# The second layer's query, output and feed-forward products as single float32 multiplications of 164 columns

### Which function is being tuned?

```python
for layer in range(2):
    proj = rms_norm(x, g_attn) @ w_in          # 1024 -> q, k, v of two mixers
    oa = dilated_attention(qa, ka, va)         # 8 heads of 64
    ob = window_attention(qb, kb, vb, sink)    # 8 heads of 64, 2 key heads
    x = x + concat(rms_norm(oa, on_a), rms_norm(ob, on_b)) @ w_out
    h = rms_norm(x, g_ffn)
    gate, up = split(h @ w_gate_up, 2)         # 1024 -> 2 x 2816
    x = x + (silu(gate) * up) @ w_down         # 2816 -> 1024
```

### What does the change do?

In the second layer, the units of queries, output projection, gate, up and down are no longer split. Each is loaded into one of 26 whole buffers (2 for query units) and multiplied as plain float32 by 164 unpadded float32 columns, in one instruction in the program per tile. The key and value units stay split, with two slots in place of three. Five units of the output projection are loaded while attention runs. The splits of the activations, the zero padding and the waits that went with them go. The first layer is as it was.

```diff
 def slot_of(l, n):
-    return (n % 2 if l == 0 else (0, 1, "tail")[n % 3]) if n < NIN else (n - NIN) % SLOTS
+    if l == 1:
+        return KEY_UNITS.index(n) % 2
+    return n % 2 if n < NIN else (n - NIN) % SLOTS
+WHOLE = WHOLE_FIRST + ["raw0"] + [f"raw{i}" for i in range(2, RAWS)] + [f"{part}{i}" for i in range(2, SLOTS) for part in ("hi", "lo")]
+def is_split(k):
+    l, n = divmod(k, NW)
+    return l == 0 or n in KEY_UNITS
...
+def ready(k):
+    return split_done(k) if is_split(k) else landed(k)
...
+def whole_product(out, k, right, at, first, last):
+    return pe.matmul(out, raws[raw_of(*divmod(k, NW))][:, at * P:(at + 1) * P], right, start=first, stop=last)
...
-                    sp.wait_ge(*split_done(prev))
+                    sp.wait_ge(*(split_done(prev) if is_split(prev) else used(prev)))
...
+                if l == 1:
+                    for n in range(NIN, NIN + len(WHOLE_FIRST)):
+                        load(base + n)
...
-                for k in LATE[l]:
-                    take_rest(base + k)
                 gate(0)
...
+                        if l == 1:
+                            if f >= 2:
+                                dve.wait_ge(downed.sem, downed.at(l, DOWN[l] * (f - 1)))
+                            nc.vector.tensor_tensor(a_own[:, f % 2, a, :], buf, hid_bank(l, kk, 1, w), ALU.mult).then_inc(gated.sem, 1)
+                            continue
...
-                                mm = product(hid_bank(l, kk, j, MOVED[l]), base + PLACE[name, f, a],
-                                             moved(l, (g_hi, g_lo), 0, c, i), c, c == 0, c == DC - 1)
+                                if l == 0:
+                                    mm = product(hid_bank(l, kk, j, w), base + PLACE[name, f, a],
+                                                 moved(l, (g_hi, g_lo), c, i), c, c == 0, c == DC - 1)
+                                else:
+                                    mm = whole_product(hid_bank(l, kk, j, w), base + PLACE[name, f, a], g_own[:, c, :],
+                                                       c, c == 0, c == DC - 1)
```

More of the change, by code:

```diff
@@ L65 @@
 QWIN = [(2, 322), (1, 164)]
-MOVED = [QWIN[0][1], 256]
 QS = 2
@@ L173, with raw_of, before @@
 SLOTS, RAWS = 10, 6
-def slot_of(l, n):
-    return (n % 2 if l == 0 else (0, 1, "tail")[n % 3]) if n < NIN else (n - NIN) % SLOTS
[L181 to L188, removed]
+WHOLE_FIRST = ["raw1", "hi0", "lo0", "hi1", "lo1"]
+WHOLE = WHOLE_FIRST + ["raw0"] + [f"raw{i}" for i in range(2, RAWS)] + [f"{part}{i}" for i in range(2, SLOTS) for part in ("hi", "lo")]
+KEY_UNITS = [u for u, z in enumerate(UNITS) if z[0] != "Q"]
+QUERY_UNITS = [u for u, z in enumerate(UNITS) if z[0] == "Q"]
+def is_split(k):
+    l, n = divmod(k, NW)
+    return l == 0 or n in KEY_UNITS
+def slot_of(l, n):
+    if l == 1:
+        return KEY_UNITS.index(n) % 2
+    return n % 2 if n < NIN else (n - NIN) % SLOTS
+def raw_of(l, n):
+    if l == 0:
+        return f"raw{n % 2 if n < NIN else (n - NIN) % RAWS}"
+    if n in KEY_UNITS:
+        return f"raw{KEY_UNITS.index(n) % 2}"
+    if n < NIN:
+        return ("tail_hi", "tail_lo")[QUERY_UNITS.index(n) % 2]
+    return WHOLE[(n - NIN) % len(WHOLE)]
+def before(place, units):
+    last, out = {}, {}
+    for k in units:
         at = place(*divmod(k, NW))
         prev, count = last.get(at, (None, 0))
-        out.append((prev, count))
+        out[k] = (prev, count)
         last[at] = (k, count + 1)
     return out
-SLOT_BEFORE = before(slot_of)
-RAW_BEFORE = before(lambda l, n: raw_of(n))
+SPLIT = [k for k in range(DEPTH * NW) if is_split(k)]
+NTH_SPLIT = {k: n for n, k in enumerate(SPLIT)}
+SLOT_BEFORE = before(slot_of, SPLIT)
+RAW_BEFORE = before(raw_of, range(DEPTH * NW))
 NEXT = {}
-for _k, (_prev, _) in enumerate(SLOT_BEFORE):
+for _k, (_prev, _) in SLOT_BEFORE.items():
     if _prev is not None and (_k // NW == _prev // NW or _k % NW < 2):
@@ L214 @@
     EARLY[0].setdefault((_n - NIN - 2) // 2, []).append(_n)
-    EARLY[1][_n - NIN - 2] = [_n]
 for _d in range(DC - 1):
     EARLY[0].setdefault(max(4, PIECES[0].index((_d, 1)) + 1), []).append(NIN + SLOTS + _d)
-LATE = [[NIN + SLOTS + DC - 1], list(range(NIN + SLOTS, NIN + SLOTS + DC))]
+LATE = [[NIN + SLOTS + DC - 1], []]
 FIRST_LOW = [PIECES[0].index((2, 1)) + 1, DC]
 def rest_on_vector(k):
-    return k < 2 or (k >= NW + NIN + 2 and k % 2 == 1)
-RESTS = [[k for k in range(DEPTH * NW) if rest_on_vector(k) == on] for on in (False, True)]
+    return k < 2
+RESTS = [[k for k in SPLIT if rest_on_vector(k) == on] for on in (False, True)]
 NTH_REST = {k: n for z in RESTS for n, k in enumerate(z)}
@@ L353, in trunk @@
         w_raw = [tensor(ctx, f"w_raw{i}", [P, D]) for i in range(2)]
+        raws = {}
+        lent = ExitStack()
+        for place in ("hi0", "lo0", "hi1", "lo1"):
+            raws[place] = tensor(lent, "w_whole_" + place, [P, D])[:]
+        lent.close()
         w_hi, w_lo = {}, {}
@@ L373, in trunk @@
         own_end = own_at + DC * TQ[1]
-        tail_at = own_end + MOVED[1] - TQ[1]
         h_keys = [[z[:, 0:DC * TK[l]].rearrange("p (c t) -> p c t", c=DC) for z in (h_hi, h_lo)] for l in range(DEPTH)]
-        h_own = [z[:, own_at:own_end].rearrange("p (c t) -> p c t", c=DC) for z in (h_hi, h_lo)]
-        w_hi["tail"], w_lo["tail"] = h_hi[:, tail_at:tail_at + D], h_lo[:, tail_at:tail_at + D]
+        lent = ExitStack()
+        tensor(lent, "to_own", [P, own_at])
+        h_own = tensor(lent, "h_own", [P, DC, TQ[1]])
+        raws["tail_hi"] = tensor(lent, "w_tail_hi", [P, D])[:]
+        tensor(lent, "to_tail_lo", [P, DC * COLS - own_end - D + own_at])
+        raws["tail_lo"] = tensor(lent, "w_tail_lo", [P, D])[:]
+        assert own_end + D <= DC * COLS and own_at + D <= DC * COLS
+        lent.close()
         sampled = ExitStack()
@@ L389, in trunk @@
         sampled.close()
+        lent = ExitStack()
+        g_own = tensor(lent, "g_own", [P, DC, TQ[1]])
+        lent.close()
         g_hi = tensor(ctx, "g_hi", [P, DC * TQ[0]], F32R)
@@ L431, in trunk @@
         x_rest = v[:, 1:NU].rearrange("p u k n -> p (u k n)")[:, 0:DC * REST].rearrange("p (c t) -> p c t", c=DC)
+        lent = ExitStack()
+        tensor(lent, "to_whole", [P, (RAWS - 2) * D])
+        for i in range(2, SLOTS):
+            for part in ("hi", "lo"):
+                raws[part + str(i)] = tensor(lent, f"w_whole_{part}{i}", [P, D])[:]
+        a_own = tensor(lent, "a_own", [P, 2, 2, TQ[1]])
+        lent.close()
         dense = ExitStack()
@@ L437, in trunk @@
             w_hi[i], w_lo[i] = (tensor(dense, f"w_{part}{i}", [P, D], F32R) for part in ("hi", "lo"))
+        for i in range(RAWS):
+            raws[f"raw{i}"] = w_raw[i][:]
         a_hi = tensor(dense, "a_hi", [P, 2, 2, TQ[0]], F32R)
@@ L458, in trunk @@
         met = sem("met")
-        w_in = [sem(f"w_in{i}") for i in range(RAWS)]
+        w_in = {place: sem("w_in_" + place) for place in raws}
         w_rounded = sem("w_rounded")
@@ L478, in trunk @@
         x_summed = Signal("x_summed", DC * len(XWIN[0]), 2 * (DC - 1) - LEFT)
-        own_copied = Signal("own_copied", 0, 4)
-        own_padded = Signal("own_padded", 0, 2)
-        padded = sem("padded")
+        own_copied = Signal("own_copied", 0, 2)
         x_gathered = sem("x_gathered")
@@ L521, in trunk @@
         o_normed = Signal("o_normed", *[2 * (n + 1) for n in NT])
-        g_rounded = Signal("g_rounded", *[DC * (n + 1) for n in NT])
+        g_rounded = Signal("g_rounded", DC * (NT[0] + 1), 0)
         beside = Signal("beside", *[len(z.use) for z in plan])
@@ L567, in split_done, with landed @@
             return w_split[rest_on_vector(k)], NTH_REST[k] + 1
+        def landed(k):
+            return w_in[raw_of(*divmod(k, NW))], 16 * (RAW_BEFORE[k][1] + 1)
+        def ready(k):
+            return split_done(k) if is_split(k) else landed(k)
         def arrive(eng):
@@ L599, in windows_of, with unit_banks @@
             return QWIN[l] if kind == "Q" else KWIN[l]
-        def unit_banks(l, u, moving=False):
+        def unit_banks(l, u):
             n, w = windows_of(l, UNITS[u][0])
             at = 3 * (u % 2) if l == 0 else 2 * (u % 3)
-            return ps[:, at:at + n, 0:max(w, 256) if moving else w]
+            return ps[:, at:at + n, 0:w]
         SETS = [2, 3]
@@ L638, in hid_bank, with moved @@
             return ps[:, (2 * k if l == 0 and k < 4 else 2 * (k % 2)) + j, 0:w]
-        def moved(l, flat, at, chunk, i):
-            at += chunk * TQ[l] + i * QWIN[l][1]
-            return [z[:, at:at + MOVED[l]] for z in flat]
+        def moved(l, flat, chunk, i):
+            at = chunk * TQ[l] + i * QWIN[l][1]
+            return [z[:, at:at + QWIN[l][1]] for z in flat]
         def cols(l, n):
@@ L656, in load @@
                 if prev is not None:
-                    sp.wait_ge(*split_done(prev))
-                sp.dma_start(w_raw[raw_of(n)][:], io["weights"][l, n]).then_inc(w_in[raw_of(n)], 16)
```

(104 more changed lines are left out.)

18 lines of the change are left out of this document (9 added, 9 removed).

### Where does the old version spend its time?

The page is one execution under the profiler, slowest core; times in us unless marked ns, Lnnn a source line. Parts: engine busy times, 40 slices in busy tenths (PEclk is TensorE's granted clock), DMA queues, the critical chain, the costliest instruction groups (busy, mean ns, idle before and its releaser), DMA issues. The chain is left out here.

```text
span 1414.9 us, 24046 instructions; the slowest of 8 cores (1405.3 to 1414.9 us)
## 1 busy us (share of the span) xinstructions
PE 1343.6 (95%) x9673; PEld 1286.3 (91%) x9673; DVE 688.8 (49%) x1448; ACT 532.3 (38%) x1015; POOL 522.3 (37%) x545
## 2 busy tenths in 40 slices
PE   5999999999998999999999999999998896799999
PEld 3999998888998999999999999998898676799999
DVE  3555646547773542222222222228766554666553
ACT  5333333437664442112222112115443344644441
POOL 1222227424432663234333234203545331654441
PEclk9999999999999999999999999999999997999999
DMA  6111214100005425344333441001432403655550
GB/s 216 49 64 65 69 64 146 37 18 10 11 3 187 126 89 153 119 150 137 102 123 119 120 149 60 31 1 65 134 111 79 139 2 121 206 186 190 193 179 20
DMA packets 38399, 142.98 MB, mean 101 GB/s; under 512 B 4176, under 2 KB 9424, under 8 KB 37200
## 3 DMA queue, kind: packets, MB, share of 16 engines
q1 hardware_dynamic: 34960, 117.83, 25.6%
q10 hardware_dynamic: 3328, 23.59, 5.5%
HBM read 134.15 MB, written 24.26 MB: 112 GB/s over the span
## 5 line engine op out<-in xcount | busy, mean ns | idle before, releaser
L737 POOL TENSOR_TENSOR w_lo<-w_raw,w_hi 128x1024 fp32r<-128x1024 f32 x140 | 346.7, 2491 | 615.2 <-ACT w_hi L843 615.0
L1488 PE MATMUL ps<-g_hi,w_hi 128*128 128x322 f32 (+1 forms) x1248 | 380.0, 305 | 14.6 <-POOL w_lo L737 4.5
L1488 PE MATMUL ps<-g_lo,w_hi 128*128 128x322 f32 (+1 forms) x1248 | 378.3, 303 | 0.0
L1488 PE MATMUL ps<-g_hi,w_lo 128*128 128x322 f32 (+1 forms) x1248 | 378.3, 303 | 0.0
L843 ACT ACTIVATE w_hi<-w_raw 128x1024 fp32r<-128x1024 f32 x178 | 180.9, 1049 | 229.7 <-PE ps L1488 205.7
L1488 PEld LDWEIGHTS ps<-g_hi,w_hi 128*128 128x128 f32 x1248 | 238.4, 191 | 16.2 <-issue 7.2
L1488 PEld LDWEIGHTS ps<-g_lo,w_hi 128*128 128x128 f32 x1248 | 238.8, 191 | 0.0
L1488 PEld LDWEIGHTS ps<-g_hi,w_lo 128*128 128x128 f32 x1248 | 238.4, 191 | 0.3 <-issue 0.2
L1445 DVE TENSOR_TENSOR silu<-silu,ps 128x322 f32<-128x322 f32 (+1 forms) x66 | 28.7, 436 | 309.7 <-ACT silu L1072 309.7
L1488 PE MATMUL ps<-h_hi,w_hi 128*128 128x344 f32 (+2 forms) x512 | 165.6, 323 | 0.0
L1488 PE MATMUL ps<-h_lo,w_hi 128*128 128x344 f32 (+2 forms) x512 | 159.7, 312 | 0.0
(11 more groups left out here) (182 smaller groups left out, 2133.3 us busy)
## 6 DMA issues: line engine op xcount, KB each, us to landing
w_raw<-weights SPq DMA_DIRECT2D x184, 512.0 KB, 4.2
shifted_a<-cache_a ACTq DMA_DIRECT2D x8, 2044.0 KB, 10.9
x<-x SPq DMA_DIRECT2D x4, 1288.0 KB, 9.8
k_s_sb<-k_s SPq DMA_DIRECT2D x2, 1792.0 KB, 10.8
v_out<-stage ACTq DMA_DIRECT2D x10, 322.0 KB, 2.2
k_out<-k_stage ACTq DMA_DIRECT2D x10, 322.0 KB, 2.4
v_near_sb<-v_near SPq DMA_DIRECT2D x2, 1024.0 KB, 14.7
v<-x SPq DMA_DIRECT2D x1, 1552.0 KB, 16.9
```

The lines of the kernel that those rows point to most:

```text
L737: nc.gpsimd.tensor_tensor(w_lo[slot][:], w_raw[raw_of(n)][:], w_hi[slot][:].bitcast(F32), ALU.subtract).then_inc(w_split[0], 1)
L1488: mm = pe.matmul(out, a[slot][:, at * P:(at + 1) * P], right[b], start=(first and i == 0), stop=(last and i == 2))
```

### How fast was the old version?

| What | Value |
|---|---|
| median of 3 runs | 1418.79 us |
| the profiled execution's own time | 1416.82 us |
| its span on the slowest core | 1414.9 us |
| TensorE busy (PE) | 1343.6 us, 95% |
| VectorE busy (DVE) | 688.8 us, 49% |
| ScalarE busy (ACT) | 532.3 us, 38% |
| GpSimd busy (POOL) | 522.3 us, 37% |
| moved by DMA | 142.98 MB, mean 101 GB/s |
| second layer: projection, attention, out projection and the rest begin at about | 978, 1097, 1187, 1214 us |

### What did the forecast say?

The prediction took the second layer's dense part to be bound by TensorE. It summed 38 us (592 tiles behind attention), 3 (query tiles) and about 8 (waits and clock) to 49 us saved, forecasting 1370 us, range 1357 to 1385.

### Faster or slower?

The kernel now needs 3.8% less time.

The changed kernel took 1376.59 us in the median of the first comparison (1355.91 to 1398.14, 4 executions; before 1418.20), a ratio of 0.9618 with a 95% interval of 0.9521 to 0.9715. Run again unchanged beside the later experiments it took 1359.03 us (1355.58 to 1377.00; before 1420.48), a ratio of 0.9563 with an interval of 0.9545 to 0.9580.

What follows compares the result with a forecast made beforehand.

Steps and rivals of the forecast that it cites:

- The cost of a pass: Second layer's dense tiles: plain float32 passes start 0.14 us apart; a tile costs 0.28 to 0.30 us, saving about 0.065.
- The weight load: TensorE in the second layer's dense part: loading full 128 x 128 weights, at most 0.116 us each, should not set the pace.
- The loads: Second layer's weight units: loads become the next limit but keep up, needing about 228 GB/s where the queue has moved 311.
- The way to 1505 us: Second layer's loads: units arrive one at a time, 4.5 us each, some 69 needing 310 us; slower had chance 0.04.
- The waits and the clock behind them: TensorE waits for first gate product, rounded norm and first weight rest shrink, with the lower clock following: together about 8 us.
- the query tiles: Second layer's 64 query tiles: save up to 4 us, 3 counted, since the rope chain on VectorE already stops TensorE at times.

### Why was the prediction right, and where it missed?

- **The main cause.** The kernel got faster because the multiplication of a 128 x 128 weight tile on TensorE, which sets the pace of the dense parts, went from three passes (records of the trace) of 256 columns, 0.355 us, to two passes of 164 columns, 0.278 us. At 0.139 us such a pass takes two cycles of 2.4 GHz a column. Over 592 tiles behind attention that is 45.6 of about 61 us. When the columns alone were put back to 256, with weights whole and all splits still gone, a tile took 0.43 us and the kernel 1448.96 us, 29 us slower than before. The relief of the other engines is thus not the main source. Nor is the missing padding by itself: with the three split passes kept and the padding alone taken away, a tile still took 0.336 us where the granted clock was 1.00. From the output projection on the clock was 0.50, a tile took 0.64 us, and the kernel 1579.70 us. It takes both, fewer passes and no padding.
- **The cost of a pass.** The prediction took 0.14 us from a lone pair of 164-column passes in the trace of before, and 0.28 to 0.30 us for a tile. Measured was 0.278, just under the low end. It reckoned with a saving of 0.065 us a tile; it was 0.077, which is 7 us more over 592 tiles (38 forecast, 45.6 found).
- **The weight load.** It was said not to set the pace, from passes of 64 columns at most 0.116 us apart. That held: with 256 columns in place of 164 the same float32 passes stood 0.215 us apart in place of 0.139, so the pace is the columns'.
- **The loads.** They were expected to keep up with a need of about 228 GB/s. They did: they ran ahead at 324 GB/s (1185 to 1290 us), and with half the bytes the kernel took 1356.50 us against 1359.03. The way to 1505 us, units that arrive one at a time, did not happen, as the queue had some ten loads under way at once (512 KB every 1.6 us at that rate, and 16.5 us from issue to landing).
- **The waits and the clock behind them.** Counted at 8 us. In the feed-forward, 187.4 of 194.0 us were passes before, and all of 146.8 after: 6.6 us of waits and low clock went (5 on most other cores). In the output projection and norm another 4.8 went (9.7 less 4.9), so 11 in all. Attention was 4.0 us shorter, which was not forecast, and shorter on all eight cores; the granted clock there was 0.96 against 0.90, and no run tells why.
- **The step that failed: the query tiles.** They were to bring 3 of a possible 4 us (4.9 at the measured cost), with the rotations on VectorE as the only limit. The projection got 1.8 us shorter. The rotations were not what took the rest: TensorE waited 5.7 us for them in place of 7.8. Its wait for a value stage grew from 2.1 to 7.0 us, and behind it 24 passes ran at a lower clock (5.16 us in place of 3.56). The order of the loads made this wait: the last value unit was queued behind a query load that waited for its buffer. With that one load moved ahead of the other the kernel took 1348.01 us (ratio 0.9499 in place of 0.9563), and the projection 108.1 us in place of 117.7. The diff has the reason: a split unit gives its raw buffer back once it is split, a whole one only when its last product is done (`used(prev)`).
- **The time.** 1370 us was forecast, with 1357 to 1385. The first median, 1376.59, lies inside, the second, 1359.03, near its lower end, and the fastest execution, 1355.58, just below it. The sum was too small by the pass cost (7 us), the waits (3) and attention (4), and too large by 1 on the query tiles. That the time still fell into the range is in part luck: without the stall that the prediction did not see, the same change took 1348.01 us, which is outside.

### What carries over to other kernels?

Count what a tile costs on TensorE as its number of passes times the distance between their starts, and read this distance, not the durations, for a pass of the same kind in the same trace. It follows the columns only when there are enough of them: here split passes with 128 x 128 weights stood 0.112 us apart with 164 columns, 0.118 with 256 and 0.148 with 322. So two plain float32 passes of 164 columns (0.278 us) can beat three split ones with or without padding (0.355 and 0.336). Before padding is taken away, ask what it is there for, and look at the granted clock afterwards: the same split passes without padding ran at 0.50. When loads share an in-order queue, a load that waits for its buffer delays every load behind it, so order them by when each is needed and when each can start.

### What did the runs show of the hardware?

- An engine can be counted busy throughout and still be granted half its clock. Three fp32r passes a tile of 164 columns each had a granted clock of 0.50 for 355 us, at 0.213 us a pass; at 256 columns the clock was 1.00 and a pass came every 0.118 us; plain float32 passes of 164 columns, 0.139 us apart, had 1.00. By the Trainium skill, "TensorE: Matmul & The Clock Gate", section "What's actually happening", the clock of the array is gated by how busy it has lately been. The busy share of the profile does not tell the level here: it was 99% (350 of 355 us) at a clock of 0.50, and 98% (191 of 195 us) over the feed-forward of the kernel before, at 0.98. What decides the level, the runs leave open.
- The 0.213 us is the pace of the weight load at half the clock, and not that of the columns. In the changed kernel's trace attention has passes of 64 columns; their timeline, then the windows around them with the granted clock as third number from the end:

```profile
351.38 2.79 PE L1689 MATMUL ps<-v,pt 128*128 128x64 f32 x24
329.95 5.22 PE L1689 MATMUL ps<-v,pt 128*128 128x64 f32 x24
1110.13 1.58 PE L1689 MATMUL ps<-v,pt 128*80 128x64 f32 x20
```

```profile
352.00:354.00 2.00, 2.00 (x20) 2.00 (x20) 1.72 (x7) 2.00 (x5) 1.71 (x5) 1.00 0.00 0
330.20:334.40 4.20, 4.20 (x22) 4.20 (x21) 2.70 (x8) 0.74 (x2) 2.74 (x6) 0.50 0.01 4
1110.20:1111.50 1.30, 1.30 (x21) 1.30 (x20) 1.21 (x4) 0.46 (x2) 0.98 (x5) 1.00 1.09 252
```

With 128 x 128 weights they start about 0.11 us apart at a clock of 1.00 and 0.213 at 0.50. Split passes of 164 columns have the same two distances, 0.112 and 0.213, so the columns do not set them. With 80 columns of weights in place of 128, and the same 64 moving, the distance is 0.07 us, so the width of the weights does. By the Trainium skill, "TensorE: Matmul & The Clock Gate", section "LDWEIGHTS (loading the stationary operand)", the time of a weight load goes by its columns over 1.2, in ns, which for 128 columns gives an estimate of 0.107 us; the trace agrees at the full clock, with about 0.11, and has twice that at half the clock.

- All eight cores at once loaded weights at 329 to 333 GB/s each from 1190 to 1230 us, and on none of them did TensorE wait for a weight unit in the dense part.
